# A hybrid Mamba-2 and gMLP layer on eight cores: the sample's gMLP joined with the last prompt supertile's, the first convolution tiles and z of part 2 moved into part 1, a new order for the sample's convolution and state

### What is the reference?

```python
h = rms_norm(x, g_pre) * (1 + scale) + shift            # shift, scale, gate from c
z, xbc, dt_raw, u, v, gt = split(h @ w_in)
xbc, conv_new = causal_conv(xbc, conv_prev, conv_w, conv_b)   # width 4, then SiLU
dt = softplus(dt_raw + dt_bias)
y, ssm_new = ssd_scan(xs, dt, a, bm, cm, ssm_prev)
ssd_out = (y + d_skip * xs) * silu(z)
v_n = layer_norm(v, g_v, beta_v)                        # v_n of the sample is an output
gmlp_out = silu(gt) * u * gmlp_spatial(v_n, w_s, b_s)   # lower-triangular W_s, 128 positions
mix = concatenate([ssd_out, gmlp_out]) @ w_out
out = x + gate * rms_norm(mix, g_post)
```

### Which lines change?

- k = 17 and k = 18 become one list, `last_of_part1`: the gMLP of main 15 and of the sample interleaved, and in it convolution tiles 0 to 2 of main 1 (g = 17) and the four `z` of main 0. `hl` 1 and the halo for it come at its start. `z` uses bank 0 in part 1.
- So that this can be, wv now lies where bufB and bufA1 of part 2 go, and those wait only for the sample's `v` (`wv_free`); the sample's WsT and Rhl are loaded into XDD.
- Both W_s are loaded at once behind the mod vectors' eight blocks, ahead of the last four of w_ada, the second into gate5's place; the sample's masked W_s is built in bufC0.
- Part 2: i = 1 has convolution tiles 3 to 5 only; `gl` 0 comes after `hl` 2. i = 16 has all six sample tiles and all four sample `z` in its first half, and a step `shd`: POOL multiplies four SH buffers, all loaded at `p2`, by their decays. i = 17 becomes the list `tail`, with the sample's state product and `hu` (now the addition alone) at its end.
- The sample's convolution keeps its rows in PSUM: TensorE writes 32 of each 35 columns, ScalarE copies the halo in and the new halo out; XR and POOL's copies are gone.

```diff
+            ("g", s, 0), ("ge", s, 0), ("xb", n + 1, 0), ("xa", n + 1, 0), ("vn", s, 0), ("u", s, 0), ("ue", s, 0),
+            ("z", 0, 0), ("ze", 0, 0), ("tp", n + 1, 0), ("g", s, 1), ("ge", s, 1), ("sl", n + 1, 0),
...
-    for k in range(n + LAG + 1):
+    for k in range(n + LAG):
         part1(k)
...
+            sconv(*((4, 5) if j == 0 else ()))
+            add(i == n and j == 0, "sl", 2 * n, 5)
             add(s_, "zs", a, j)
             add(s_, "sg", a, j, 0)
             add(s_, "ew", a, j, 0)
             add(s_, "em", a, j, 0)
             add(j == 1 and i < n, "hc", n + i + 1)
+            add(i == n and j == 0, "shd")
             add(o_, "o", c, t, 3)
...
+    def tail():
+
+        for step in (("tx", n, 0), ("lx", n, 0), ("o", n - 1, 1, 0), ("mz", n, 0), ("tb", n, 0), ("bt", n, 0), ("cb", n, 0),
+                     ("mc", n, 0), ("zs", n, 0), ("sg", n, 0, 0), ("ew", n, 0, 0), ("em", n, 0, 0), ("o", n - 1, 1, 1),
+                     ("sg", n, 0, 1), ("ew", n, 0, 1), ("em", n, 0, 1), ("o", n - 1, 1, 2), ("o", n - 1, 1, 3),
+                     ("ym", n, 0, 0), ("ye", n, 0, 0), ("oe", n - 1, 1), ("ym", n, 0, 1), ("ye", n, 0, 1),
+                     ("o", n, 0, 0), ("o", n, 0, 1), ("o", n, 0, 2), ("o", n, 0, 3), ("ms", n, 0), ("oe", n, 0), ("hu", n, 0)):
+            add(True, *step)
...
-            banks = [0 if kind in ("g", "u") else 1] if part == 1 else [turn]
+            banks = [0 if kind in ("g", "u", "z") else 1] if part == 1 else [turn]
...
-                    e.dma_start(out=wsst[:], in_=wsT_d[1]).then_inc(d_ws, 16)
+                    e.dma_start(out=wsst2[0][:], in_=wsT_d[1]).then_inc(d_ws, 16)
+                    e.dma_start(out=wsst2[1], in_=wsT_d[0]).then_inc(d_ws, 16)
...
-                    for sq in range(2):
-                        e.dma_start(out=SH[sq][:], in_=sssm_d[sq]).then_inc(d_sh[sq], 16)
+                    for sq in range(4):
+                        e.dma_start(out=SH[sq][:], in_=sssm_d[sq]).then_inc(d_sh, 16)
...
+                elif kind == "shd":
+                    e.wait_ge(d_sh, 64)
+                    e.wait_ge(g_free[g_use[("cu", n + LAG)][0]], g_use[("cu", n + LAG)][1])
+                    for sq in range(4):
+                        e.tensor_tensor(out=SH[sq][:].rearrange("p (h q) -> p h q", q=64),
+                                        in0=SH[sq][:].rearrange("p (h q) -> p h q", q=64),
+                                        in1=totS[:, 16 * sq:16 * sq + 16][:, :, None].to_broadcast([128, 16, 64]), op=ALU.mult
+                                        ).then_inc(sh_decayed, 1)
...
+                            rows = psX[c][:, 0:140].rearrange("p (s l) -> p s l", l=35)
+                            src, dst = rows[:, :, 3:35], acc[m % 2][:, c, 0:128].rearrange("p (s l) -> p s l", l=32)
+                            e.wait_ge(d_sc, 16)
+                            e.copy(out=rows[:, :, 0:3], in_=halo[:, i, :, :]).then_inc(conv_halo, 1)
+                            e.wait_ge(conv_halo, i + 1)
+                            e.copy(out=halo[:, i, :, :], in_=rows[:, :, 32:35]).then_inc(conv_saved, 1)
```

More of the change, by code:

```diff
@@ L147, in part1 @@
         add(ml, "u", m, 3)
+        add(cv, "sl", g, 4)
         add(ml, "ue", m, 3)
-        add(cv, "sl", g, 4)
         add(ml, "me", m, 0)
@@ L177, in conv, with sconv @@
             for w in what:
[L178 to L183, removed]
+                add(cv and i < n and not (i == 1 and t < 3), w, n + i, t)
+        def sconv(*ts):
+            for t in ts:
+                add(i == n, "xb", 2 * n, t)
+                add(i == n, "xa", 2 * n, t)
+                add(i == n, "tp", 2 * n, t)
+                if t:
+                    add(i == n, "sl", 2 * n, t - 1)
         def half(j, c, t):
@@ L227, in half @@
             conv(p + 2, "tp")
-            add(zv, "z", i, 2 * j)
-            add(zv, "ze", i, 2 * j)
+            zs_ = (2 * j, 2 * j + 1) if i < n else (0, 1, 2, 3) if (i == n and j == 0) else (None, None)
+            add(zv and zs_[0] is not None, "z", i, zs_[0])
+            add(zv and zs_[0] is not None, "ze", i, zs_[0])
             add(s_, "ym", a, j, 0)
             add(s_, "ye", a, j, 0)
-            add(zv, "z", i, 2 * j + 1)
-            add(zv, "ze", i, 2 * j + 1)
+            for z_ in zs_[1:]:
+                add(zv and z_ is not None, "z", i, z_)
+                add(zv and z_ is not None, "ze", i, z_)
             add(s_, "ym", a, j, 1)
@@ L238, in part2 @@
         add(i < n, "hl", i + 1)
+        add(i == 1, "gl", 0)
         half(0, b, 1)
         half(1, a, 0)
+    def tail():
[4 more added lines that the diff above has]
+                     ("o", n, 0, 0), ("o", n, 0, 1), ("o", n, 0, 2), ("o", n, 0, 3), ("ms", n, 0), ("oe", n, 0), ("hu", n, 0)):
+            add(True, *step)
     add(True, "p2")
-    add(True, "gl", 0)
-    add(True, "hl", 1)
     add(True, "m2", 0, 0)
-    add(True, "hc", n + 1)
-    for i in range(1, n + 2):
+    for i in range(1, n + 1):
         part2(i)
+    tail()
     rows = [p for p in plan if p[0] == "xs"]
@@ L426, in build @@
         GG = [sb("GG0", [128, D], F32), sb("GG1", [128, D], F32)]
-        SH = [sb("SH0", [128, D], F32), sb("SH1", [128, D], F32)]
+        SH = [sb("SH%d" % i, [128, D], F32) for i in range(4)]
         SHb = [sb("SHb%d" % i, [128, D], BF16) for i in range(4)]
@@ L1014, in pe_prog @@
                             r = e.matmul(psQ[:, gr * 128:(gr + 1) * 128], lhsT=vhat[j][:, gr * 128:(gr + 1) * 128],
-                                         rhs=WsT[:, gr, :], start=False, stop=(q == 3))
+                                         rhs=(WsT_s if s == n else WsT)[:, gr, :], start=False, stop=(q == 3))
                         r.then_inc(q_full, 1)
@@ L1170, in act_prog @@
                     m = N["xb"][("xb", g, t)]
-                    if g == 2 * n:
-                        if t >= 2:
-                            e.wait_ge(taps, 6 * (m - 2))
-                            e.wait_ge(xr_saved, t - 1)
-                        for c in range(2):
-                            e.wait_ge(x_full, 2 * (m - 1) + c + 1)
-                            e.copy(out=XR[t % 2][:, c, :, 3:35], in_=psX[c][:, 0:128].rearrange("p (s l) -> p s l", l=32)
-                                   ).then_inc(xr_full, 1)
                     if m > 2:
@@ L1469, in dve_prog @@
                         e.wait_ge(d_gc[s % 2], 16 * (s // 2))
+                    if s == 0 and t == 0:
+                        e.wait_ge(d_scr, 32)
                     b_, n_ = g_use[("g", s, t)]
```

115 lines of the change are left out of this document (55 added, 60 removed).

### Where does the old version spend its time?

The page is one execution under the profiler, slowest core; times in us unless marked ns, Lnnn a source line. Parts: engine busy times, 40 slices in busy tenths (PEclk is TensorE's granted clock), DMA queues, the critical chain, the costliest instruction groups (busy, mean ns, idle before and its releaser), DMA issues.

```text
span 1678.1 us, 34397 instructions; the slowest of 8 cores (1656.9 to 1678.1 us)
## 1 busy us (share of the span) xinstructions
PE 1438.4 (86%) x11958; PEld 1016.9 (61%) x11958; DVE 1025.6 (61%) x2080; ACT 860.5 (51%) x1479; POOL 623.1 (37%) x482
## 2 busy tenths in 40 slices
PE   5657999999999998998854899999999999999773
PEld 2435666666666666676643566666666666666431
DVE  0355757766766777775532476777777777777553
ACT  1244545555555555554431466666666666666530
POOL 1001222222222222222111266666666666666532
PEclk9666999999999999999976799999999999999976
DMA  8993212333333222211123122222222222221113
GB/s 234 194 211 91 77 57 72 101 101 102 89 89 101 77 77 77 76 52 64 38 76 83 39 76 77 76 76 77 77 77 77 76 77 77 76 77 70 58 40 113
DMA packets 78807, 144.82 MB, mean 86 GB/s; under 512 B 9613, under 2 KB 50583, under 8 KB 78639
## 3 DMA queue, kind: packets, MB, share of 16 engines
q1 hardware_dynamic: 59759, 108.50, 19.5%
q0 software_dynamic: 18880, 34.11, 9.7%
HBM read 121.02 MB, written 38.39 MB: 95 GB/s over the span
## 4 chain that ended last, share of the span: by engine, by line
PE 43%; DVE 26%; issue 9%; ACT 6%; POOL 6%; DMA 5%; SPq 3%; DVEq 0%; ACTq 0%; POOLq 0%
DVE acc L1425 12%; PE psX L889 10%; PE psG L855 9%; PE psO L1084 7%; PE psO L912 4%; POOL EW L791 3%; DVE tmpo L1643 2%; DVE ZS L1610 2%; DVE xs L1353 1%; SPq L553 1%; PE psG L958 1%; ACT EW L1322 1%; DMA ada<-w_ada 1%; DVE stats L1483 1%; DMA xin<-xp 1%
## 5 line engine op out<-in xcount | busy, mean ns | idle before, releaser
L1425 DVE SCALAR_TENSOR_TENSOR acc<-psX,smallc,acc 128x256 f32<-128x256 f32 x1056 | 433.1, 476 | 106.8 <-ACT acc L1191 106.8
L889 PE MATMUL psX<-hT,wx 128*128 128x259 bf16 (+1 forms) x2912 | 372.1, 283 | 80.1 <-DVE acc L1425 51.9
L889 PEld LDWEIGHTS psX<-hT,wx 128*128 128x128 bf16 x2912 | 285.8, 101 | 160.5 <-issue 94.0
L1191 ACT ACTIVATE acc<-psX,smallc 128x256 f32<-128x256 f32 (+1 forms) x364 | 198.3, 562 | 323.9 <-PE psX L889 323.5
L791 POOL TENSOR_TENSOR EW<-EW,mCBT 128x1024 bf16<-128x1024 bf16 x66 | 140.5, 2140 | 246.2 <-ACT EW L1322 246.2
L693 POOL TENSOR_TENSOR small<-small,smallc 128x2 f32<-128x2 f32 (+1 forms) x33 | 23.0, 697 | 390.7 <-DVE small L1363 390.7
L855 PE MATMUL psG<-hM,wu 128*128 128x256 bf16 (+1 forms) x1088 | 137.0, 283 | 4.1 <-ACT sgt L1267 2.9
L855 PE MATMUL psG<-hM,wg 128*128 128x256 bf16 (+1 forms) x1088 | 128.1, 272 | 6.3 <-DVE bufC L1473 6.3
L855 PE MATMUL psG<-hT,wz 128*128 128x256 bf16 (+1 forms) x1088 | 128.1, 272 | 0.7 <-ACT bufB L1278 0.4
L1084 PE MATMUL psO<-wout,bufB 128*128 128x512 bf16 x528 | 126.9, 384 | 0.0
L1084 PE MATMUL psO<-wout,gC 128*128 128x512 bf16 x528 | 125.6, 381 | 1.2 <-DVE tmpo L1643 1.2
(11 more groups left out here) (175 smaller groups left out, 2251.4 us busy)
## 6 DMA issues: line engine op xcount, KB each, us to landing
xin<-xp SPq DMA_DIRECT2D x32, 512.0 KB, 4.3
xin<-xc SPq DMA_DIRECT2D x32, 512.0 KB, 4.4
res<-xc SPq DMA_DIRECT2D x32, 512.0 KB, 4.7
yc<-res POOLq DMA_DIRECT2D x32, 512.0 KB, 4.4
ada<-w_ada SPq DMA_DIRECT2D x12, 1024.0 KB, 14.6
ht_scr<-hM SPq DMA_DIRECT2D x16, 512.0 KB, 3.0
gc_scr<-bufC SPq DMA_DIRECT2D x16, 512.0 KB, 2.6
hT<-ht_scr SPq DMA_DIRECT2D x16, 512.0 KB, 4.1
```

The lines of the kernel that those rows point to most:

```text
L889: r = e.matmul(psX[c][:, 0:W], lhsT=wx[:, kc, (2 * t + c) * 128:(2 * t + c + 1) * 128], rhs=hT[g % 2][:, kc, 4:132] if g == 2 * n else hT[ ...
L1191: e.activation(out=dst, in_=src, func=AF.Identity, scale=cw[:, i, 3:4], bias=cb[:, i:i + 1]).then_inc(acc_full, 1)
L1425: op = e.scalar_tensor_tensor(out=dst, in0=src, scalar=cw[:, i, k:k + 1], in1=dst, op0=ALU.mult, op1=ALU.add)
```

### How fast was the old version?

| | us |
|---|---|
| time, median of 3 runs (1679.60, 1684.28, 1686.51) | 1684.28 |
| time of the profiled execution | 1679.63 |
| its span, slowest core (core 7) | 1678.1 |
| spans of the 8 cores | 1656.9 to 1678.1 |
| TensorE busy | 1438.4 (86%) |
| VectorE busy | 1025.6 (61%) |
| ScalarE busy | 860.5 (51%) |
| POOL busy | 623.1 (37%) |

### What happened to the run time?

The edit saved 2.4% of the run time.

The changed kernel takes 1641.05 us, the median of four runs (1639.4 to 1646.2), against 1681.94 for the kernel before (1678.2 to 1686.5): a ratio of 0.976, 95% interval 0.973 to 0.980. The profiled execution took 1646.2 with a span of 1644.5 on its slowest core (core 5; of before it was core 7). So the change makes the kernel faster by 2.4%.

What follows compares the result with a forecast made beforehand. TensorE, busy 40.9 of 42 us in steady part 2, was taken as the bound, with lost time in the passage between parts and the last 110 us. 1682 − 29 (passage) − 10 (tail) + 3 (start) = 1646 us, range 1625 to 1664.

Steps and rivals of the forecast that it cites:

- The passage, 29: From part 1 to part 2: tile 3 of main 1 starts at 921.5 instead of 950.3, gain 29 us, between 21 and 37.
- The second is a load: Ahead of part 2's first convolution: TensorE's 21.5 us wait was read as the late load of hT of main 1.
- VectorE's stand stays: Passage: VectorE still waits for gvB and bvB, now holding z 0; VectorE free at 867.9 instead of 870.4.
- The tail, 10: Last 110 us: half 0 loses 8, half 1 gains 3.6, the rest 20, half clock costs 5; gain 10, between 2 and 18.
- The start, 3: Start: 512 KB more of W_s ahead of supertile 2's x costs 3 us, of up to 5.3.
- the sign's 6: Start: x of supertile 2 landing over 6 us later would show the forecast wrong.
- At no cost: Moved `sl` 4, gvB's first load, moved buffers and the steady stretches were said to cost nothing.
- (a): Rival on the tail: it gives nothing, as POOL's decays and serial tiles eat the loads' gain; 1656 us, chance 0.15.
- (b): Rival on the passage: its stand mostly moves, VectorE's wait holding z and tiles too; gain 20, 1655 us, chance 0.13.
- (d): Rival, slower: TensorE stays at half clock into part 2; after two supertiles 1728 us; chance 0.03.
- (e): Rival: the joined part waits as long as both did; only the tail's 10 less the start's 3 remain; 1675 us, chance 0.03.
- (c): Rival on passage and tail: shared bank's turns covered and clock stays up, gains 37 and 18; 1627 us, chance 0.08.

Runs made afterwards that it cites:

- vec_behind: Changed kernel with the sample's two vectors loaded early and VectorE's two operations with them moved behind the third eviction of the sample's u: 1627.7 us.
- decays_early: Changed kernel with POOL's four decays of the sample's states moved ahead of its first product of the same half: the rest to the end fell by 6.4 us.
- tiles_two: Changed kernel with the sample's six convolution tiles in turn in two accumulator banks: the rest to the end is 5.2 us shorter.
- ws_late: Changed kernel with the second W_s load (512 KB) issued behind the first mask again: 1637.4 us.
- joint_best: Changed kernel with the changes of vec_behind, decays_early and ws_late together: 1619.7 us.
- joint_two: joint_best with the two accumulator banks of tiles_two added: 1614.1 us, 4.2% under the kernel before.
- vec_early: Changed kernel with the sample's two vectors gvB and bvB loaded early, VectorE's order unchanged: the passage from part 1 to part 2 fell by 4.0 us.

### Why the prediction held, and where it did not

**The base and the sum.** Forecast 1682 less 36. The time lost 40.9, and the mean core over all runs 41.0: 5 more than forecast. The slowest core lies 6.1 above the mean of its eight in both kernels, so the choice of the slowest core explains nothing of it. By the profiles the tail gave 4.4 more than forecast, the stretch ahead of the passage 1.8 that no step named, the start 0.5 more, and the passage up to 4.4 less. These misses partly cancel, and that is luck.

**The passage, 29.** By the forecast tile 3 came 108.1 us after the last prompt tile of part 1 (921.5 less that tile's 813.4 in the trace of before); the mean core has 107.5. On core 5, which is 5.9 us later at that tile (819.3), the forecast points fall at 873.9, 895.9 and 927.4 for the restart, the end of the last u and tile 3; they came at 875.7, 898.9 and 930.6. Of the 1.8 at the restart, 1.2 are VectorE's multiplication, which took 2.41 instead of 1.23: see the last section. So the new passage was forecast well; the old one was read from one core, and core 7 had 136.9, 4.8 above the mean of its profile. That makes the gain on the mean core 24.6 and not 29; as the profile of before is of a short execution, how far 29 really missed is not known.

**"The second is a load", and "the 21.5 us of hT can't come back": the step that failed.** With the load alone moved, a stand of 12.2 us came back at the same product, as a wait for POOL's halo copy behind M2. The prediction read one wait where two lay one behind the other. The sum was not hurt, because the change moves the copy with the load; the reason given for it was only half of it.

**VectorE's stand stays.** It did: 10.7 us of TensorE, where it was 10.8, for the same two vectors. vec_behind shows that taking it away shortens the passage by 12.0 us.

**The tail, 10.** The mean core gained 14.4. Half 0 was put at 40 (41.1 measured), half 1 at 16 (18.3), the rest at 41.5 (39.2), and 5 were set aside for half clock: 102.5 against 98.6. Two terms were too large. Half clock took 2.1 in half 1, which decays_early gets back, and 1.7 in the rest of cores 2 and 5 (5.30 for the sixteen matmuls at 1620.09, 3.62 for the sixteen behind them), so 2.5 on the mean core. And the rest is 38.8 without it, 2.7 less than forecast. How much half clock is in half 0 no run separates; the granted clocks of core 5 in the three stretches were 0.93, 0.88 and 0.76. The price of the decays (7.6) is 7.47 in the trace, and decays_early shows that their place lengthened the half; the tiles' chain, put at 3.8 a tile, runs at 3.5 to 3.8 (1547.01 to 1550.56, for one), and tiles_two shows that its being serial cost 5.2. The Trainium skill (GPSIMD Engine Reference, Engine selection) has such work at about twice VectorE's time, by an estimate from it 9.8 for the four; the measured 7.47 is 1.53 times VectorE's 1.22, and it decides.

**The start, 3.** 2.5 by the stages, and ws_late returns all of it. Why it is 2.5 and not 5.3 is not shown: no run varies the length of the pieces, which was the forecast's reason. On the traced cores x of supertile 2 landed 10.0 us later, of which 4.9 lie ahead of the first product, so 5.1, under the sign's 6. The Trainium skill (DMA: Bandwidth & Descriptors, Queues, rings and completion order) has the queues served in turn, packet by packet; read as equal shares, as the prediction weighed it, the whole 5.3 would have gone, and the measurement is under half of that.

**At no cost.** The loads of four SH ahead of hT 2 and gC cost nothing that shows: from the passage to the end no product waits for a DMA, on any core. A gain that no step named is in the stretch between the start and the passage, 1.8 us: see the last section.

**Rivals.** (a) and (b) priced the tail at 0 and the passage at 20; both gave more. What (b) said of VectorE's wait holding z was so all the same: it kept 12.0 us that the change did not win. (d) did not come: the granted clock is 0.86 in 916 to 958 and 1.00 from 958. (e) is out with the passage. (c), everything covered, is 14 us beyond the median; joint_best and joint_two reach it, by taking away the stand and the chain rather than by cover.

### What carries over to other kernels?

A stand's releaser is the event that came last, and behind a late load a second wait can hide: before a load is moved, look up what else its consumer waits for and where that is queued; a copy of 0.21 us behind M2 kept 9.5 here. Where an engine that works in order waits for something ahead of a small eviction that frees a shared bank, move the waiting work behind the evictions; loading its data earlier gave 4.0 us, the order 8.0. Work for an otherwise idle engine belongs into its stand (19.0 us here), not between two steps of a chain: the same four decays in the other place made the kernel's last stage 6.4 us shorter. And a stage read from one execution can be off: the profile of before was some 4 us shorter than the kernel usually runs.

### What did the runs show of the hardware that was not expected?

**VectorE's operations with both inputs in SBUF waited for POOL's.** The multiplication takes 1.22 us in vec_early and took 2.41 after the change; the addition takes 1.23 in the earlier trace rows and took 2.88 on all eight cores of vec_early. In both long cases POOL's product of 2.1 us was running when VectorE began. After the change it was this one:

```profile
867.02 2.12 POOL L807 TENSOR_TENSOR vhat<-vhat,gvBb 128x1024 bf16<-128x1024 bf16 x1 [5.62 <-ACT vhat L1331]
```

It ends at 869.14, and VectorE's operation at 870.21, 1.07 after it; in vec_early POOL ends at 864.86 and VectorE at 865.94, 1.08 after it. That is as if VectorE had stood until POOL was done. The other way round POOL pays. In the kernel before (core 7) VectorE's decay began first, and POOL's product took 3.06 where it else takes 2.12; the addition that followed, with one input in PSUM (psQ), ran beside the same product and was not lengthened:

```profile
1652.35 1.23 DVE L1458 TENSOR_TENSOR SH<-SH,totS 128x1024 f32<-128x1024 f32 x1 [2.93 <-DMA SH<-sssm]
1653.75 1.22 DVE L1463 TENSOR_TENSOR SH<-SH,psQ 128x1024 f32<-128x1024 f32 x1 [0.17 <-DVE SH L1458]
```

```profile
1652.50 3.06 POOL L791 TENSOR_TENSOR EW<-EW,mCBT 128x1024 bf16<-128x1024 bf16 x1 [13.85 <-ACT EW L1322]
```

The Trainium skill (SBUF — State Buffer, SBUF: two separate sides) says that an operation of VectorE with two inputs in SBUF and one of GpSimd exclude one another for the whole instruction; these traces agree with it.

**Short stretches at half clock in part 1.** From the first group of eight transposes of a supertile to its third, TensorE's timeline of part 1 has 10.5 to 10.9 us, and at times 11.6 to 12.0. In core 0 of the kernel before, the first stretch below lies in an interval of 11.9 (granted clock 0.65, columns as above) and the second in one of 10.9:

```profile
357.00:360.00 3.00, 2.95 (x21) 2.15 (x21) 0.61 (x2) 2.96 (x6) 0.00 (x0) 0.65 0.00 0
...
486.00:489.00 3.00, 2.38 (x25) 2.00 (x26) 0.64 (x3) 2.13 (x6) 0.00 (x0) 1.00 0.00 0
```

TensorE had done the same products ahead of both, with the same stands of 0.98, 0.49 and 0.72 (0.98, 0.48 and 0.72 ahead of the second), so the rows do not show why the clock fell in one. Thirteen supertiles of part 1 have 4.1 such longer intervals a core before and 3.3 after. Besides, nearly every core before has one of 10.8 and one of 10.9, and none has them after. Counted over 10.5, the intervals come to 5.9 us a core before and 4.0 after (two profiles): that is the 1.8 us by which the stretch got shorter, within 0.1. Why there are fewer stays open.
